# Landing the first sixteen modulation pieces in borrowed tiles instead of a ring of four

### What is the reference?

```python
def modulation(cond, w_mod, b_mod):
    m = jax.nn.silu(cond) @ w_mod + b_mod          # (2048) @ (2048 x 12288)
    return jnp.split(m[..., None, :], N_MOD, axis=-1)
...
    sm, cm, gm, sf, cf, gf = modulation(c, mod_w[l], mod_b[l])
    h = rms_norm(xs, norm_mix_pre[l]) * (1 + cm) + sm
    q_a, ... = split_projection(h, w_in[l])        # h @ w_in
    o_a = neighbourhood_attention(q_a, k_a, v_a, cache_a_k[:, l], cache_a_v[:, l], rpb_a[l])
```

### Which lines change?

The first 16 modulation pieces (chunks 0 and 1) no longer share four places. Pieces 0 to 3 land in `mraw`, and pieces 4 to 15 in twelve places that nothing uses yet: eight in `z`, two in `qkt`, `hid` and `sil`, each with a semaphore of its own. SyncE issues them without waiting for a place. Only one projection piece stands between the two chunks; the other three of the first four come behind the second chunk, and ScalarE and VectorE split them after the first quarter of the input instead of ahead of everything. GpSimd makes the position table's copy after `xt_ready` has reached 2 (the first quarter of the input is split), and no longer ahead of the power.

```diff
+        def mod_place(q):
+            if not RING <= q < 2 * UNIT:
+                return mraw[:, q % RING]
+            i = q - RING
+            if i >= 10:
+                return (hid, sil)[i - 10][:]
+            t = z[:, i // 4, i % 4 * KB * CH + 4 * P:][:, 0:KB * CH] if i < 8 else qkt[:, 8 * (i - 8):8 * (i - 7), :].rearrange(
+                "p h c -> p (h c)")
+            return t.rearrange("p (t n) -> p t n", t=KB)
...
         def mraw_ready(engine, q):
-            engine.wait_ge(mraw_landed[q % RING], 16 * (q // RING + 1))
+            if RING <= q < 2 * UNIT:
+                engine.wait_ge(first_landed[q - RING], 16)
+            else:
+                engine.wait_ge(mraw_landed[q % RING], 16 * ((q - 2 * UNIT) // RING + 2 if q >= RING else 1))
...
-                        mod_room(q)
-                        sp.dma_start(mraw[:, q % RING], src.rearrange("(t p) n -> p t n", p=P)).then_inc(
-                            mraw_landed[q % RING], 16)
+                        if q >= 2 * UNIT:
+                            mod_room(q)
+                        sp.dma_start(mod_place(q), src.rearrange("(t p) n -> p t n", p=P)).then_inc(
+                            first_landed[q - RING] if RING <= q < 2 * UNIT else mraw_landed[q % RING], 16)
...
             for m in range(2):
-                mod_chunk(m, 0, range(0, 4), start_chunk(m))
-                if m == 0:
-                    for q in range(LEAD):
-                        start_load(q)
-                mod_chunk(m, 0, range(4, 8), start_chunk(m))
+                mod_chunk(m, 0, range(UNIT), start_chunk(m))
+                for q in range(1, LEAD) if m else range(1):
+                    start_load(q)
...
-            load(rpb_pad, a["c_zero"], pad_cleared)
...             (the table's three loads and their waits, moved as they are)
             power(ms[:], rstd[:], ms_ready, 1, rstd_ready)
+            pool.wait_ge(xt_ready, 2)
+            load(rpb_pad, a["c_zero"], pad_cleared)
...
             def start():                       # ScalarE
-                for m in range(2):
-                    mod_row(m)
+                mod_row(0)
+                split(0, 0)
+                mod_row(1)
                 act.wait_ge(vec_ready, 1)
                 pre_pair(0, 0, 0)
+                for q in range(1, LEAD):
+                    split(0, q)
...
-            for j in range(LEAD):
-                split(0, j)
             act.wait_ge(x_loaded, 32)
...
-                for m in range(2):             # VectorE
-                    mod_cols(m, start_chunk(m))
+                mod_cols(0, start_chunk(0))
+                split(0, 0)
+                mod_cols(1, start_chunk(1))
                 part(0)
+                for q in range(1, LEAD):
+                    split(0, q)
```

More of the change, by code:

```diff
@@ L405, in build_program @@
         mraw_landed = [sem(f"mraw_landed_{i}") for i in range(RING)]
+        first_landed = [sem(f"first_landed_{i}") for i in range(2 * UNIT - RING)]
         mod_used = sem("mod_used")
@@ L730, in _ @@
             power(ms[:], rstd[:], ms_ready, 1, rstd_ready)
+            pool.wait_ge(xt_ready, 2)
+            load(rpb_pad, a["c_zero"], pad_cleared)
+            pool.wait_ge(pad_cleared, 16)
+            load(rpb_pad[:, GRID - 16:GRID + 15].rearrange("(g r) c -> g r c", r=3),
+                 a["rpb_a"].rearrange("l h r c -> (l h) r c")[:, 6:9, :], pad_filled)
+            pool.wait_ge(pad_filled, 16)
+            load(rpb_rows, rpb_pad.unsqueeze(0).broadcast_to([GRID, DEPTH * NH * 3, PADW]), pad_copied)
+            pool.wait_ge(pad_copied, 16)
             for l in range(DEPTH):
@@ L888, in mod @@
                     mraw_ready(pe, ring_piece(m, j))
+                    w = mod_place(ring_piece(m, j))
                     for kb in range(KB):
@@ L891, in mod @@
                         g = 32 * (k % 4)
-                        mm = pe.matmul(bank["M"][g:g + 32, :], cond[:, 2 * k:2 * k + 32], mraw[:, j % RING, kb, :],
+                        mm = pe.matmul(bank["M"][g:g + 32, :], cond[:, 2 * k:2 * k + 32], w[:, kb, :],
                                        start=(k < 4), stop=(k >= KD - 4))
```

### What does the profiler show before the change?

How to read it: one execution, slowest core, us unless ns; L and a number is a source line. 1 busy time by engine, 2 the same in 40 slices (tenths; PEclk the granted TensorE clock), 3 DMA queues, 4 the chain that set the end, 5 groups by cost and what they waited for, 6 DMA issues and landing times.

```text
span 2386.5 us, 27970 instructions
## 1 busy us (share of the span) xinstructions
PE 2284.0 (96%) x10686; PEld 1801.0 (75%) x10686; DVE 1624.8 (68%) x1739; ACT 985.6 (41%) x1277; POOL 69.2 (3%) x97
## 2 busy tenths in 40 slices
PE   5999889899999999999999999899999999999998
PEld 1776666578878888788876887687888888878886
DVE  2555464369888889889887997647888545454455
ACT  2332342264444444334436334347444444434443
POOL 1000110000000000000000001000000000000000
PEclk7999999999999999999999999999999999999999
DMA  8799879958878878778875896865877666656664
GB/s 309 277 354 330 305 239 331 324 168 307 280 259 292 290 259 296 248 273 290 286 259 179 306 331 236 305 198 177 282 267 253 204 193 190 189 183 194 188 220 149
DMA packets 269317, 609.91 MB, mean 256 GB/s; under 512 B 19116, under 2 KB 19296, under 8 KB 267840
## 3 DMA queue, kind: packets, MB, share of 16 engines
q1 hardware_dynamic: 264832, 589.37, 72.6%
q0 software_dynamic: 4352, 18.76, 2.1%
HBM read 603.79 MB, written 5.45 MB: 255 GB/s over the span
## 4 chain that ended last, share of the span: by engine, by line
PE 86%; DMA 6%; DVE 3%; issue 2%; ACT 2%; POOL 1%; SPq 1%; POOLq 0%; DVEq 0%; ACTq 0%
PE bank_A L845 40%; PE bank_B L845 39%; DMA mraw<-in_mod_w 5%; PE bank_X L931 2%; PE bank_M L903 2%; PE bank_M L892 1%; DVE wlo L1440 1%; DMA raw<-in_w_out 1%; PE bank_T L923 1%; ACT whi L1152 1%; ACT junk L1166 0%; DMA raw<-in_w_gate 0%; SPq L553 0%; PE bank_M L834 0%; POOL rstd L703 0%
## 5 line engine op out<-in xcount | busy, mean ns | idle before, releaser
L1440 DVE TENSOR_TENSOR wlo<-raw,whi 128x1024 fp32r<-128x1024 f32 x724 | 880.8, 1222 | 623.3 <-ACT whi L1152 622.6
L1152 ACT CAST whi<-raw 128x1024 fp32r<-128x1024 f32 x724 | 759.4, 1050 | 1190.4 <-PE bank_A L845 571.7
L845 PE MATMUL bank_A<-whi,xt_lo 128*128 128x512 f32 x1088 | 431.2, 396 | 3.7 <-DVE xt_lo L1489 3.7
L845 PE MATMUL bank_B<-whi,xt_lo 128*128 128x512 f32 x1104 | 433.9, 393 | 0.0
L845 PE MATMUL bank_B<-wlo,xt_hi 128*128 128x512 f32 x1104 | 430.3, 390 | 0.0
L845 PE MATMUL bank_B<-whi,xt_hi 128*128 128x512 f32 x1104 | 430.2, 390 | 0.0
L845 PE MATMUL bank_A<-wlo,xt_hi 128*128 128x512 f32 x1088 | 427.2, 393 | 0.0
L845 PE MATMUL bank_A<-whi,xt_hi 128*128 128x512 f32 x1088 | 426.5, 392 | 0.0
L1461 DVE SCALAR_TENSOR_TENSOR acc<-mraw,cond,acc 128x1024 f32<-128x1024 f32 x300 | 371.1, 1278 | 0.0
L845 PEld LDWEIGHTS bank_A<-whi,xt_lo 128*128 128x128 f32 x1088 | 206.3, 190 | 64.0 <-issue 21.7
L845 PEld LDWEIGHTS bank_B<-whi,xt_lo 128*128 128x128 f32 x1104 | 207.6, 188 | 54.9 <-issue 12.8
(11 more groups left out here) (227 smaller groups left out, 1606.5 us busy)
## 6 DMA issues: line engine op xcount, KB each, us to landing
mraw<-in_mod_w SPq DMA_DIRECT2D x384, 512.0 KB, 5.8
raw<-in_w_gate SPq DMA_DIRECT2D x176, 512.0 KB, 4.4
raw<-in_w_up SPq DMA_DIRECT2D x176, 512.0 KB, 4.5
raw<-in_w_down SPq DMA_DIRECT2D x176, 512.0 KB, 5.0
raw<-in_w_in SPq DMA_DIRECT2D x144, 512.0 KB, 5.3
raw<-in_w_out SPq DMA_DIRECT2D x64, 512.0 KB, 5.0
gate_mix<-gate_rows POOLq DMA_DIRECT2D x4, 1024.0 KB, 8.3
gate_ffn<-gate_rows POOLq DMA_DIRECT2D x4, 1024.0 KB, 9.0
```

Source lines behind the costliest of these rows:

```text
L845: mm = pe.matmul(bank[f"{pair}{s}"][:], xs[:, k, t], w[:, kb, :], start=(k == first and n == 0), stop=(k == (nk - 1 if last is None else l ...
L1152: act.copy(weights(u * UNIT + ph)[0], raw[:, ph % RING]).then_inc(hi_ready, 1)
L1440: dve.tensor_tensor(lo, raw[:, ph % RING], hi.bitcast(F32), ALU.subtract).then_inc(lo_ready, 1)
```

### How long did it take before?

| | before |
|---|---|
| median of 3 runs | 2382.43 us (2381.47 to 2394.24) |
| profiled execution | 2388.32 us, span 2386.5 us |
| TensorE busy, share of the span | 96% |
| device memory traffic | 609.91 MB, mean 256 GB/s |
| first modulation matmul starts | 16.32 us |
| ScalarE squares `x` (eight times) | 20.66 to 26.65 us |
| GpSimd waits for the table's copy, then takes the power | 26.72 to 34.85 us |
| first projection matmul starts | 54.74 us |

### Did it help?

The kernel needs nearly the same time, 0.31% less.

In 20 runs each the changed kernel took 2381.07 us and the kernel before 2385.06 us (medians); the ratio is 0.9969 with a 95% interval of 0.9959 to 0.9978. That ratio stands for 7.4 us (5.2 to 9.8 us), where 12.4 us were forecast, and 2381.07 us lies above the forecast range of 2365 to 2378 us. The ratio is not the quotient of the two medians, which lie only 4.0 us apart (the means of the same runs: 6.5 us); by each of these the gain is smaller than the forecast one. Ratios are of fast runs; a single run of the changed kernel with its ring of four back took 5871.84 us and is in no ratio.

What follows compares the result with a forecast made beforehand. The prediction took modulation loads to bound the start and TensorE the projection stage: projection 12.5 us earlier, nothing taken off for late pieces and moved copy, giving 2370 us, range 2365 to 2378 us.

Steps and rivals of the forecast that it cites:

- The start: First 55 us: the last modulation piece lands near 31 to 32 us, the projection starts near 42 us, 12.5 us earlier.
- The tail: From the last modulation piece's end on TensorE to the first projection matmul: stays at 8.0 us.
- What the forecast ascribed it to: Before the projection: all sixteen modulation pieces issued at once, with 11.4 MB ahead of the last one.
- The step that failed: From the first projection matmul on: TensorE always busy, DMA at 0.94, so the stage moves forward as a whole.
- This term: Projection stage: late pieces and moved copy (8.6 us) fit in the loads' pause from 56 to 65 us; nothing taken off.
- The rival: Projection stage: late pieces and copy share DMA near its limit, TensorE runs dry, ending near 2395 us; chance of slower 0.04.
- its sum: Whole kernel: the predicted time of 2370 us.

### Why was the prediction wrong in size, and where?

**The main cause of the measured time.** The first projection matmul starts 14.05 us earlier, at 40.69 instead of 54.74 us, and the gain comes from there. What remains of it is less because the projection stage behind it is fed by DMA with almost nothing to spare: bytes that move out of the start into the stage are paid there. The second burst of modulation (pieces 20 to 23, between projection pieces) took 1.92 us in the kernel before and 6.40 us in the changed one, 59.27 to 65.67 us:

```profile
73.38 1.92 PE L892 MATMUL bank_M<-mraw,cond 128*32 128x512 f32 x16
```

```profile
59.27 1.07 PE L907 MATMUL bank_M<-mraw,cond 128*32 128x512 f32 x8
62.52 1.05 PE L907 MATMUL bank_M<-mraw,cond 128*32 128x512 f32 x4 [2.18 <-DMA mraw<-in_mod_w]
63.86 1.81 PE L907 MATMUL bank_M<-mraw,cond 128*32 128x512 f32 x4 [0.29 <-DMA mraw<-in_mod_w]
```

TensorE waited 2.47 us for transfers. The rest of the loss is slower work behind the waits: four matmuls took 1.05 us behind the first wait, at a granted clock of 1.00, and 1.81 us behind the second, at 0.55 (a quarter of 1.92 us would be 0.48), and the next twelve projection matmuls took 3.79 us at 0.77 (2.95 us in the kernel before). At the third burst the lead was 8.8 us, and 8.1 us were left at the attention's first load.

The position table's copy (1143 KB), put into the first bursts, shows best that traffic is what is paid. Made three times there instead of once, the second burst ended 34.9 us behind the first projection matmul instead of 25.0 us, 5.0 us for each further copy, and the whole took 2388.91 us, a ratio to the kernel before of 1.0011 (0.9997 to 1.0025) instead of 0.9969 (0.9959 to 0.9978): two more copies cost 0.42%, or 10 us. With the copy delayed to 107 us the burst waited for nothing and ended 20.9 us behind, as in the kernel before (20.6 us); the ratio was 0.9950, but its interval (0.9931 to 0.9970) overlaps that of the change.

**The start: right, and a little better.** The forecast had all sixteen modulation pieces landed near 31 to 32 us, the second chunk through TensorE near 34 us, a tail of 8.0 us from there and the projection at 42 us. The last piece was issued at 20.64 us and landed 10.9 us later; the chunk was through at 34.35 us. The tail was 6.3 us, as TensorE's eight turns of the modulation row took 1.05 us instead of 1.87 and those of the input 0.94 instead of 1.82, at a granted clock of 1.00 instead of 0.50. The forecast had no clock in it, so this 1.7 us is luck.

**What the forecast ascribed it to: partly.** The parts of the change stand in for one another, so their shares do not add up. Undone one at a time in the changed kernel, the sixteen places cost the start 3.3 us (43.97 us), the three projection pieces loaded and split early again 2.2 us (42.86 us) and the copy put back in front 1.3 us (41.97 us), 6.8 of 14.05 us together, and starts of equal work differ by up to 1.9 us. The copy moved alone, in the kernel before, brought 5.5 us (49.20 us). How much the projection pieces bring alone was not run.

**The step that failed: the stage.** The forecast took the stage behind the first projection matmul to move forward as a whole, and said of the pause of the loads from 56 to 65 us: "in that slack the late pieces and the moved copy (8.6 us) should fit. I take off nothing for them but widen the range upward." This term, put at nothing, measured 4.4 of 14.05 us by the end of the second burst and 6.0 us by the attention's first load. The empty 9 us were no property of the stage. They were there because, while TensorE stood waiting up to 54.74 us, DMA had already run as far ahead as the ring of modulation pieces allowed: SyncE issued nothing from 48.2 to 64.2 us, 16.0 us of it waiting for TensorE to free a place. A start 14 us earlier uses that up. The count of bytes says so: up to the end of the second burst the same work needs nearly the same bytes, 22.2 MB in 76 us before and 22.9 MB in 66 us after, so the mean rate had to rise from 292 to 347 GB/s. These are the DMA views, 0 to 76 us before and 0 to 66 us after:

```profile
DMA packets 10420, 22.19 MB, mean 292 GB/s; under 512 B 892, under 2 KB 1008, under 8 KB 10098
```

```profile
DMA packets 10773, 22.88 MB, mean 347 GB/s; under 512 B 906, under 2 KB 1022, under 8 KB 10451
```

The stretch in which TensorE was busy for all of 20 us at a DMA share of 0.94 was read as a stage bounded by TensorE that moves forward as a whole. The 0.94 was the other half of that row: where transfers are this dense there is little room for 1143 KB more. At 107 us there was most, because the ring of projection pieces had just stood full (DMA share 0.44 from 90 to 100 us), and the copy cost 1.9 us of lead. With the copy at 170 us, in just that steady state, a burst took 6.05 us, and the lead went from 12.8 us there to 7.6 us at the attention.

**The rival had the right mechanism.** The forecast's way to a slower kernel was late pieces and copy sharing a DMA near its limit, TensorE dry in the bursts, 2395 us, 25 us above its sum. That mechanism is what happened, at a quarter of the price: 6 us of lead.

**The late splits.** The three pieces that are split late close the ring, and DMA moved 16 and 11 GB/s around 40 us. They alone did not starve the burst: with the copy at 107 us and the splits as late, DMA fell to 14 GB/s at the same place and the second burst waited for nothing. With the pieces loaded and split between the chunks again, the projection started 2.2 us later and the burst lagged 3.3 us less: a trade of about equal sides.

**Why the start's lead is not the gain.** Every one of these kernels started its projection 5.5 to 15.9 us before the kernel before, and none kept all of it. The copy moved alone kept 3.0 of 5.5 us up to the attention, and its time did not change (1.0004). What the kernel has reached by the attention's first load is the better sign; it goes with the measured gain for most of them (8.1 us and 7.4, 13.6 and 11.9, 10.1 and 9.3, 1.1 and none), but not for all (12.5 and 6.0 with the copy back in front, 7.4 and 2.9 with the ring of four back).

**What stays open.** With the copy put back to its old place in front, the trace reaches the attention 12.5 us ahead, yet the ratio was 0.9975 (0.9962 to 0.9988). Whether that placing is better than the change's is not settled by these times. In the profiled pair the lead is 8.1 us at 234 us, 10.8 at 504, 8.0 at 1275 and 6.6 at the end; as single executions of the changed kernel lie between 2375.8 and 2386.2 us, what moves there isn't ascribed to the change.

### What carries over to other kernels?

A stage with TensorE at 100% and DMA above 90% has two limits, not one: before moving traffic into it, or starting it earlier, add up the bytes that it needs up to some point inside it and divide by the time that is left. A slack that a queue shows behind a long wait belongs to the wait; it goes when the wait goes. A wait of TensorE can cost more than its length: here 2.3 us of waits made one burst 4.1 us longer, with the granted clock at 0.61 behind them, and 0.7 us made another 1.9 us longer at a clock of 1.00. When a start is sped up, read the lead again some hundred microseconds later, before believing it.

### What did the runs show of the hardware?

The 5.0 us that each further copy added to the lag are not all transfer time. TensorE's waits for modulation pieces rose from 2.7 to 10.3 us with two more copies, 3.8 us for each; the rest is slower work behind the waits, at a granted clock of 0.50 from 62 to 73.84 us. The queue of the copies held 29.5% of the engines' time in 38 us, by estimate 3.7 us for each of three copies, which is near the 3.8 us of waits. The DMA views show the sharing, of the changed kernel (40 to 70 us) and of the one with three copies (38 to 76 us; queue: packets, MB, share of 16 engines, then landing of a piece):

```profile
q1 hardware_dynamic: 4497, 8.69, 80.7%
q0 software_dynamic: 144, 1.19, 9.6%
...
mraw<-in_mod_w SPq DMA_DIRECT2D x10, 512.0 KB, 7.2
```

```profile
q1 hardware_dynamic: 4200, 8.09, 61.7%
q0 software_dynamic: 304, 3.53, 29.5%
...
mraw<-in_mod_w SPq DMA_DIRECT2D x10, 512.0 KB, 9.6
```

The copies' queue takes its share beside that of the weights, which falls from 80.7% to 61.7%, and a piece lands in 9.6 us instead of 7.2; the burst's four pieces were issued in the same few microseconds as the three copies (48.08 to 50.99 and 48.42 to 49.96 us). The Trainium skill, "DMA: Bandwidth & Descriptors", section "Queues, rings and completion order", says that each DMA engine goes round between the queues that have work for it, a packet at a time. Both queues moving at once and the longer landing fit that; no run here shows the order of the packets.

The start of the projection differs by 1.9 us between executions whose work up to there is the same: 40.69 us in the changed kernel, 38.83 us with the copy at 107 us. The second chunk's 32 matmuls took 6.23 us in the one and 5.07 in the other, and the granted clock from 30 to 35 us was 0.67 and 0.97 (first row of the changed kernel, then of the other):

```profile
30.00:35.00 5.00, 4.27 (x24) 0.79 (x16) 0.00 (x0) 0.59 (x1) 0.00 (x0) 0.67 1.05 408
```

```profile
30.00:35.00 5.00, 4.26 (x40) 2.29 (x32) 0.65 (x5) 0.59 (x1) 0.00 (x0) 0.97 1.05 408
```

TensorE had waited for ScalarE's row before that in both, and the clock rose from 0.50 to 1.00 near 33.3 us in the one, 1 us before the chunk's end, and near 30.2 us in the other, 2.3 us before it. Two microseconds of lead in a single trace of this start may be the clock alone; this is why lags, counted from the first projection matmul, were compared above. They are not free of it either: the first 24 projection matmuls took 6.96 us in the changed kernel, 8.01 with the copy at 107 us and 8.36 in the kernel before, so that the burst's loss in the changed kernel is, if anything, larger than its lag says.
